# Token half by token half: the decode of chosen entries, and the first tile behind each norm

### What does this kernel compute?

```python
# first block, each layer
q = (xt @ w_query).reshape(T, 8, 2, 128)
scores = einsum('thpc,hpnc->thpn', q, sub_keys)          # 128 keys, two halves
top_s, top_i = top_k(scores, 16)
cand_s = top_s[:, :, 0, :, None] + top_s[:, :, 1, None, :]
cand_i = top_i[:, :, 0, :, None] * 128 + top_i[:, :, 1, None, :]
best_s, best_pos = top_k(cand_s.reshape(T, 8, 256), 16)
idx = take_along_axis(cand_i.reshape(T, 8, 256), best_pos)   # "decode"
gate = softmax(best_s)
y[t] = sum over the 128 chosen e of gate * gelu(x[t] . expert_u[e]) * expert_v[e]
# each sublayer of both blocks
h = layer_norm(ALPHA * h + sublayer(h)) ; the next sublayer begins with h @ w
```

### What does the change do?

- Decode: each token half is decoded, transposed and turned into one-hot rows by itself; the second half's transposes come after 14 matmuls of the fourth of the tiles that run beside the rows. These tiles are seven in place of six. A new table says behind which matmul each group of rows stands. The sum over 16 entries, one reduction, becomes four adds, each half as wide as the one before.
- Norm: the first tile's matmuls are cut into token halves of 128 columns, and the first half's stand ahead of the second half's transposes (not for the memory query tile, where both transposes come first).
- A second plain tile, in place of a split one, follows in both blocks' projections and in the second block's MLP; of the query tiles three are plain in place of two.
- The transform of a bias band, which stood between the two blocks, moves into the second block's projections.

```diff
-EARLY = 10
-PROJ_A, PROJ_B = 9, 10
+EARLY = 9
+PROJ_A, PROJ_B = 8, 9
 SPLIT_A = PROJ_A + 2 * PAIRS - BLK
 GATE_B = 11
-SPLIT_B = PROJ_B + GATE_B + 2 * MLP_PAIRS - 1
+SPLIT_B = PROJ_B + GATE_B + 2 * MLP_PAIRS - 2
...
-        def up_as_turned(pe, m, w, bank, release):
+        TURNED = [5, 6, 7, 0]
+
+        def turned_tile(pe, m, w, bank, turn=True, release=None):
+
+            for tt in range(TT):
+                if turn:
+                    pe_turn_x(pe, m - 1 if m else None, [tt])
+                for c in range(KC):
+                    pe.wait_ge(xt_ready, 2 * KC * m + (KC * tt + c + 1))
+                    if release is not None and tt == TT - 1 and c == KC - 1:
+                        release()
+                    for fb in range(2):
+                        at = fb * SEQ + tt * P
+                        last = nc.tensor.matmul(ps[bank][:, at:at + P], w[:, c, fb * P:(fb + 1) * P],
+                                                xT[:, c, tt * P:(tt + 1) * P], start=(tt == 0 and c == 0 and fb == 0),
+                                                stop=(c == KC - 1), skip_group_check=True)
+            return last
+
+        def second_tile(w, bank, release):
 
             for fb in range(2):
                 for c in range(KC):
-                    if fb == 0:
-                        pe.wait_ge(xt_ready, 2 * KC * m + (KC + c + 1))
-                    if fb == 1 and c == KC // 2:
+                    if fb == 0 and c == 3:
                         release()
                     last = nc.tensor.matmul(ps[bank][:, fb * SEQ:(fb + 1) * SEQ], w[:, c, fb * P:(fb + 1) * P],
                                             xT[:, c, :], start=(c == 0), stop=(c == KC - 1))
-            return last
+                    if fb == 0 and c == 3:
+                        last.then_inc(tile_done, 1)
+            last.then_inc(tile_done, 1)
...
-        FIRST_WQ = 2
+        FIRST_WQ = 3
...
+        GROUP_AT = [max(0, 3 * n - 6) for n in range(GROUPS // 2)] + \
+            [16 * 4 + 4 + 14 * n // 5 for n in range(GROUPS // 2)]
+        SECOND_ROWS = EARLY + 3
+
         def groups_ahead(at):
-            return min(GROUPS, (4 * at + 10) // 11)
+            return sum(g < at for g in GROUP_AT)
...
-            up_as_turned(pe, 2 * l, chunks(A_PROJ), 4, small_and_norm_read).then_inc(tile_done, 1)
+            turned_tile(pe, 2 * l, chunks(A_PROJ), 4)
+            arrived(pe, 1, l, A_PROJ + 1)
+            second_tile(chunks(A_PROJ + 1), 5, small_and_norm_read)
             pe.wait_ge(xl_ready, 2 * l + 1)
-            for j in range(1, 6):
+            for j in range(2, 6):
...
+            def turn_chosen(tt):
                 pe.wait_ge(chosen_ready, l * TT + (tt + 1))
                 for c in range(3):
                     last = nc.tensor.transpose(ps[tt][:, c * P:(c + 1) * P], chosen[:, tt, c, :], ident)
                 last.then_inc(sel_mm, 1)
+
+            for j in range(EARLY - 1):
+                early_up(j)
+            pe.wait_ge(key_ev, l * 8 + 8)
+            turn_chosen(0)
             early_up(EARLY - 1)
...
+                    if j == SECOND_ROWS and m == 14:
+                        turn_chosen(1)
...
+                if j == SECOND_ROWS:
+                    chosen_out(1)
...
-                    step.after(nc.vector.tensor_reduce(chosen[:, tt, s, :], hot, AX.X, ALU.add))
+                    for w in (8, 4, 2):
+                        step.after(nc.vector.tensor_tensor(hot[:, :, 0:w], hot[:, :, 0:w], hot[:, :, w:2 * w], ALU.add))
+                    step.after(nc.vector.tensor_tensor(chosen[:, tt, s, :], hot[:, :, 0], hot[:, :, 1], ALU.add))
...
+            base = l * (2 * GROUPS)
+            for tt in range(TT):
+                decode(tt)
...
-            carry_wait()
-            base = l * (2 * GROUPS)
-            with dve.Fori(0, GROUPS // 2) as i:
-                for b in range(2):
-                    one_hot(0, base, 2 * i, 16 * i + 8 * b, b)
+                carry_wait()
+                with dve.Fori(tt * GROUPS // 4, (tt + 1) * GROUPS // 4) as i:
+                    for b in range(2):
+                        one_hot(0, base, 2 * i, 16 * i + 8 * b, b)
...
+                if l == 0 and j == 6:
+                    pe.wait_ge(t_in, 16)
+                    for b in range(4):
+                        last = nc.tensor.matmul(ps[b][:, :], cs[:, CONST["flip"]],
+                                                band_in[:, 512 * b:512 * b + 512], start=True, stop=True)
+                    last.then_inc(t_flip, 1)
...
-            up_as_turned(pe, norm + 1, chunks(B_XQ), 4, lambda: norm_read(pe, norm + 1)).then_inc(tile_done, 1)
+            turned_tile(pe, norm + 1, chunks(B_XQ), 4, turn=False, release=lambda: norm_read(pe, norm + 1))\
+                .then_inc(tile_done, 1)
...
-            up_as_turned(pe, norm + 2, chunks(B_MLP), 4, lambda: norm_read(pe, norm + 2)).then_inc(tile_done, 1)
+            turned_tile(pe, norm + 2, chunks(B_MLP), 4)
+            arrived(pe, 2, l, B_MLP + 1)
+            second_tile(chunks(B_MLP + 1), 5, lambda: norm_read(pe, norm + 2))
```

More of the change, by code:

```diff
@@ L125, in close @@
         assert self.n == self.per_layer, f"{self.n} steps"
-DVE_A, DVE_B = 132, 117
+DVE_A, DVE_B = 144, 117
 def program(nc, stream, x_in, consts, table, scratch, out):
@@ L310, in pe_turn_x @@
                         pe.wait_ge(ln_half, n * 2 * TT + (2 * tt + g + 1))
+                    elif TURNED[2 * tt + g] == 0:
+                        pe.wait_ge(t_ev, 1)
                     for j in range(4):
                         c = 4 * g + j
-                        last = nc.tensor.transpose(ps[4 + 2 * tt + g][:, j * P:(j + 1) * P],
+                        last = nc.tensor.transpose(ps[TURNED[2 * tt + g]][:, j * P:(j + 1) * P],
                                                    x[:, tt, c * P:(c + 1) * P], ident)
@@ L698, in pe_up, with wide_bank, pe_up_wide @@
             ins.then_inc(tile_done, 1)
-        def wide_bank(j):
-            return 4 + 2 * (j % 2)
-        def pe_up_wide(pe, k, s, sums, i, j):
+        def wide_bank(j, flip):
+            return 4 + 2 * ((j + flip) % 2)
+        def pe_up_wide(pe, k, s, sums, i, j, flip=0):
             pe.wait_ge(lo_ready, 2 * s + 8 * i + (2 * j + 2))
@@ L736, in dve_wide_block @@
         def dve_wide_block(dve, block, l, k, s, g, factor, plain=0):
+            flip = plain // 2
+            if plain:
+                dve.sem_inc(u_sum, plain)
             for j in range(plain, 4):
@@ L739, in dve_wide_block @@
                 if j > plain:
[L740 to L743, removed]
+                    dve_sum(dve, block, l, k, 0, j - 1, flip)
             with dve.Fori(1, BLK // 4 - 1) as i:
@@ L746, in dve_wide_block @@
                     dve_low(dve, k, s, i, j)
-                    dve_sum(dve, block, l, k, i, j - 1)
+                    dve_sum(dve, block, l, k, i, j - 1, flip)
             for j in range(4):
@@ L757, in act_apply_sum, with act_wide_block @@
             nc.scalar.activation(h, h, func).then_inc(u_act, 1)
[L759 to L765, removed]
+        def act_wide_block(act, block, l, k, sums, func, plain=0):
+            for j in range(plain, 4):
+                act_high(act, block, l, k, 0, j, free=(plain > 0))
+                if plain == 0 and j >= 2:
                     act_apply_sum(act, sums, 0, j - 2, func)
+            for j in range(plain):
+                act_apply(act, block, l, k, 0, j, func)
             with act.Fori(1, BLK // 4) as i:
@@ L1211, in act_block1 @@
             act_split_x(act)
-            act_high(act, 1, l, A_PROJ, 0, 1, free=True)
+            for j in range(2, 4):
+                act_high(act, 1, l, A_PROJ, 0, j, free=True)
             act.wait_ge(lam_sum, l + 1)
@@ L1231, in act_block1 @@
             for j in range(6):
-                if j < 4:
+                if 2 <= j < 4:
                     act_high(act, 1, l, A_PROJ, 0, j + 2)
@@ L1324, in act_block1, with chosen_out @@
                         nc.scalar.activation(gexp[:, tt, :, :], gexp[:, tt, :, :], ACT.Exp).then_inc(g_exp, 1)
-            for tt in range(TT):
+            def chosen_out(tt):
                 act.wait_ge(sel_mm, l * TT + (tt + 1))
@@ L1375, in dve_block1 @@
             dve_split_x(dve, 2 * l)
-            for j in range(1, 3):
-                dve_low(dve, A_PROJ, l * SPLIT_A - 1, 0, j)
+            for j in range(2, 4):
+                dve_low(dve, A_PROJ, l * SPLIT_A - 2, 0, j)
             dve.wait_ge(lam_exp, l + 1)
@@ L1381, in dve_block1 @@
             step.after(nc.vector.tensor_tensor(neglam, neglam, smA[:, 1:2], ALU.subtract))
-            for j in range(3, 7):
-                dve_low(dve, A_PROJ, l * SPLIT_A - 1, 0, j)
+            for j in range(4, 7):
+                dve_low(dve, A_PROJ, l * SPLIT_A - 2, 0, j)
             def low_after(u):
                 if u == 0:
-                    dve_low(dve, A_PROJ, l * SPLIT_A - 1, 0, 7)
+                    dve_low(dve, A_PROJ, l * SPLIT_A - 2, 0, 7)
```

(78 more changed lines are left out.)

27 lines of the change are left out of this document (12 added, 15 removed).

### What did one profiled run look like?

The page is one execution under the profiler, slowest core; times in us unless marked ns, Lnnn a source line. Parts: engine busy times, 40 slices in busy tenths (PEclk is TensorE's granted clock), DMA queues, the critical chain, the costliest instruction groups (busy, mean ns, idle before and its releaser), DMA issues. The chain is left out here.

```text
span 3017.1 us, 50691 instructions
## 1 busy us (share of the span) xinstructions
PE 2921.2 (97%) x19226; PEld 2499.5 (83%) x19226; DVE 2024.4 (67%) x3838; ACT 1348.2 (45%) x2045; POOL 147.1 (5%) x76
## 2 busy tenths in 40 slices
PE   8999999999999999899999999999998999999898
PEld 7688888899888877888889988889876888887687
DVE  4489866788667647997678875774635666563666
ACT  4442444444444544334444444445534444552543
POOL 0052000000000004400000000010000001000000
PEclk9999999999999999999999999999999999999999
DMA  5243355544555524425554455554333555334454
GB/s 214 89 179 131 124 195 181 195 154 152 190 186 188 188 98 168 140 100 194 186 190 168 140 194 182 207 184 166 112 135 144 186 190 188 137 110 153 162 187 153
DMA packets 68019, 493.52 MB, mean 164 GB/s; under 512 B 7576, under 2 KB 7584, under 8 KB 8352
## 3 DMA queue, kind: packets, MB, share of 16 engines
q1 hardware_dynamic: 67568, 490.42, 45.0%
q0 software_dynamic: 304, 1.06, 0.1%
HBM read 490.39 MB, written 1.06 MB: 163 GB/s over the span
## 5 line engine op out<-in xcount | busy, mean ns | idle before, releaser
L860 ACT ACTIVATE tile_h<-ring 128x1024 fp32r<-128x1024 f32 x644 | 646.7, 1052 | 802.3 <-PE ps L791 442.3
L909 DVE TENSOR_TENSOR ring_l<-ring,tile_h 128x1024 fp32r<-128x1024 f32 x648 | 764.0, 1220 | 359.1 <-ACT tile_h L860 354.7
L711 PE MATMUL ps<-x_hl,tile_h 128*128 128x512 f32 x1504 | 530.2, 398 | 1.6 <-issue 1.6
L713 PE MATMUL ps<-x_hl,ring_l 128*128 128x256 f32 x1504 | 421.5, 280 | 0.0
L711 PEld LDWEIGHTS ps<-x_hl,tile_h 128*128 128x128 f32 x1504 | 282.5, 188 | 72.0 <-issue 2.3
L713 PEld LDWEIGHTS ps<-x_hl,ring_l 128*128 128x128 f32 x1504 | 283.8, 189 | 0.2
L789 PE MATMUL ps<-tile_h,w_odd 128*128 128x512 f32 x640 | 249.9, 391 | 4.0 <-DVE w_odd L933 4.0
L789 PE MATMUL ps<-tile_h,w_even 128*128 128x512 f32 x640 | 249.4, 390 | 3.6 <-DVE w_even L933 3.6
L790 PE MATMUL ps<-ring_l,w_odd 128*128 128x512 f32 x640 | 249.0, 389 | 0.0
L790 PE MATMUL ps<-ring_l,w_even 128*128 128x512 f32 x640 | 249.0, 389 | 0.0
L791 PE MATMUL ps<-tile_h,w_odd 128*128 128x512 f32 x640 | 249.0, 389 | 0.0
(11 more groups left out here) (340 smaller groups left out, 5872.5 us busy)
## 6 DMA issues: line engine op xcount, KB each, us to landing
ring<-stream SPq DMA_DIRECT2D x464, 1024.0 KB, 4.8
cs<-consts SPq DMA_DIRECT2D x1, 1712.5 KB, 8.5
x<-x_in SPq DMA_DIRECT2D x1, 1024.0 KB, 4.9
arena<-scratch POOLq DMA_DIRECT2D x1, 1024.0 KB, 7.7
out<-x SPq DMA_DIRECT2D x2, 512.0 KB, 2.6
tab<-table SPq DMA_DIRECT2D x1, 1.0 KB, 8.2
scratch<-arena POOLq DMA_DIRECT2D x1, 12.0 KB, 5.0
```

The costliest lines, as they stand in the source:

```text
L711: nc.tensor.matmul(both, uh[:, c, f], x_hl[:, :, c, :], start=(c == 0), stop=False, skip_group_check=True)
L713: ins = nc.tensor.matmul(bank[:, SEQ:2 * SEQ], ul[:, c, f], x_h[:, c, :], start=False, stop=(c == KC - 1), skip_group_check=True)
L860: nc.scalar.activation(tile_h[:, j % 2, n], slot(k + j)[:, n], ACT.Copy).then_inc(hi_ready, 1)
L909: nc.vector.tensor_tensor(low_of(k + j)[:, n], slot(k + j)[:, n], tile_h[:, j % 2, n].bitcast(F32), ALU.subtract).then_inc(lo_ready, 1)
```

### How long did it take before?

| | before |
|---|---|
| time, median of 3 runs | 3021.17 us (3020.09 to 3023.12) |
| the profiled execution's own time | 3018.93 us |
| its span | 3017.1 us |
| PE busy | 2921.2 us (97%) |
| PEld busy | 2499.5 us (83%) |
| DVE busy | 2024.4 us (67%) |
| ACT busy | 1348.2 us (45%) |

### What was predicted before the run?

TensorE was taken as the bound, busy 2921 of 3017 us. Norms, 17 to 18 us, and decode, 10 us, sum to 27 us, taken as 24: 2997 us, range 2986 to 3008; faster 0.88, within 0.2% 0.08.

### Did it help?

The kernel needs nearly the same time, 0.42% more.

| | before | after |
|---|---|---|
| time, median | 3021.17 us (3020.09 to 3023.12, 5 runs) | 3034.40 us (3032.19 to 3034.93, 5 runs) |
| span of the profiled execution | 3017.1 us | 3032.6 us |
| PE busy | 2921.2 us | 2933.4 us |
| DVE busy | 2024.4 us | 2002.4 us |
| ACT busy | 1348.2 us | 1332.4 us |

The change made the kernel slower, by 13.2 us: the ratio after to before is 1.0042, with a 95% interval of 1.0031 to 1.0054. The prediction, 2997 us, lies on the other side.

What follows compares the result with a forecast made beforehand.

Steps and rivals of the forecast that it cites:

- 17.5 us at the norms: Waits behind the norms: 2.5 us gained at each of five places, 3 at the start, 1 at each memory query tile.
- some of it handed back: Later stages return part of the 27 us summed from norms and decode, so 24 us was taken.
- half of the first tile runs inside the wait between the two halves' transposes: At the norms: about 3.5 us of matmuls run inside TensorE's wait of 2.80 us between the token halves' transposes.
- The second plain tile covers the wait for the first split tile: Behind the norms: it covers a wait of 1.26 us, costing 1.1 to 1.5 us more than the split tile replaced.
- The memory query tiles: Norm part at the two memory query tiles: 1 us gained at each.
- The decode: 5 us per layer: Decode of chosen entries: the wait of 7 to 8 us per layer goes, gaining 5 us per layer, 10 in all.
- cheaper sums: VectorE's decode: four sums of 2.29 us become chains of adds, an estimated 0.8 us cheaper each.
- earlier start: VectorE starts about 2.5 us earlier behind the norm, a gain counted in the decode part.
- less 1 to 2 us: Decode part: VectorE loses 1 to 2 us waiting for transposes.
- the clock stay full: TensorE's granted clock, 0.89 in the stretch with the decode's wait, should stay full.
- VectorE's own saving set the gain: Behind the decode's wait VectorE is as full as TensorE, so what VectorE saves sets the gain: 5 us per layer.
- The strongest other way: Slower, near 3030 us: TensorE stands for most of the second half's decode, over 10 us of unhidden matmuls; slower 0.04.

### Why was the prediction wrong?

The prediction took two gains, about 17.5 us at the norms and 10 us at the decode, and with some of it handed back 24 us in all. The kernel became 13.2 us slower.

**The step that failed: half of the first tile runs inside the wait between the two halves' transposes.** In the kernel before TensorE waited 2.8 us there, for VectorE, and 3.5 us of matmuls were to fill it. That needs the tile's weights, and the prediction never asked when they land. At the norm ahead of layer 1's projections the weight tile lands 7.7 us after the norm's first residual; the old order asked for it at 9.3 us, after both halves' transposes, and so never waited for it. The new order asks for it at about 4 us. The releaser of the old wait was read as the only thing that was missing, where it was only the last of two.

**Main cause of the measured outcome: at six places (the projections of both blocks and the first block's queries) TensorE now waits for a weight tile that hasn't arrived.** The waits behind the norms are 21.4 us in 6 pieces on the stream of weights, where they were 21.1 us in 9 on VectorE. With a tile that lies in the ring already in its place, and the same matmuls, the kernel took 3008.92 us, 25.5 us less than the kernel after and 0.38% less than before. And the new code puts that wait ahead of the first half's transposes, which need no weights: this alone cost 10.0 us by the medians (3024.42 us with the transposes moved ahead of it) and sends the second half's transposes from 8.0 to 13.75 us behind the residual.

So the change added matmuls and did not get the time that was to pay for them. TensorE stood idle for 95.9 us of the profiled execution before, 99.2 us after and 83.1 us with the weights at hand. Its busy time at full clock, estimated as the busy time less half of what ran at a granted clock of 0.50, is 2906.6 us before (2921.2 less half of 29.1), 2921.8 us after (2933.4 less half of 23.2) and 2920.2 us with the weights at hand (2922.3 less half of 4.1): some 14 to 15 us more work in both. With the weights at hand 12.8 us of idle time go and about 12.5 us that the lower clock cost; without them the idle time grows by 3.3 us and only about 3 us of clock come back.

TensorE's order is fixed by the program. The Trainium skill, "PSUM — Partial Sum Buffer", section "Engine vs sequencer instructions", says that matmuls start and complete in program order, and that ScalarE's and VectorE's queues are strictly first in, first out. The trace agrees: the eight transposes stood 3.68 us behind the weight tile's arrival, and started 3.6 us sooner behind the residual once they came ahead of that wait.

**The second plain tile covers the wait for the first split tile.** It moves that wait instead. ScalarE's rounding now begins with the third tile of the stream, for which it stood 5.69 us in layer 1's projections, with the finished first tile's copy behind it in its program; TensorE waited 5.87 us for this copy. With the copy put first, on top of the transposes first, the kernel took 3019.72 us in place of 3024.42. This stretch, from 139.3 to 147.3 us the largest loss, is where the order of the transposes mattered least: with them first it still took 146.8 us. With the weights at hand it took 143.4 us; by that trace TensorE still stood 6.34 us for the copy and ran on behind this wait at a granted clock of 0.50 (1026.20 to 1030.00). In layer 0's queries the third plain tile made ScalarE wait 5.93 us for the fourth, and VectorE's search for the top entries began 8 us later behind the norm. What this delay costs by itself was not measured apart.

**Where the step held: the MLP norms.** There the weights are in the ring. The first tile was through 13.9 us after the residual in place of 17.5, and the change at these two norms alone, on top of the decode part, took 7.0 us off (3014.06 against 3021.04 us): 3.5 us each by the medians, 2.2 by the profiled executions, where 2.5 was counted. The memory query tiles, counted at 1 us each, gave 0.3 us in each of the two memory stretches.

**The decode: 5 us per layer.** The wait of 7 to 8 us went, as said, and in layer 0 the granted clock rose from 0.89 to 1.00 in that stretch. But the decode part alone took 3021.04 us, a ratio of 1.0003 (0.9994 to 1.0013) to before. The prediction's own terms, 3.2 us from cheaper sums and 2.5 us from an earlier start, less 1 to 2 us, make 3.7 to 4.7 us, not 5, and none of them held its size. The sum as a chain of adds was taken to be 0.8 us cheaper and is 0.32 us cheaper (1.97 against 2.29 us), 1.3 us per layer with four sums in place of 3.2. And the loss behind it was put at 1 to 2 us per layer: TensorE now waits 3.3 us for chosen entries, 6.7 us for one-hot rows and 3.6 us more for the first down tile, in two layers, against 15.4 us that went, so all but 1.8 us came back. The earlier start hung on the norms: in the whole change VectorE's search in layer 0 starts 8 us later, not 2.5 us earlier. Nor did the clock stay full everywhere: in the decode part alone TensorE waits 2.29 us for the first down tile in both layers, and the granted clock in the 3 us behind that wait is 1.00 in layer 0 and 0.50 in layer 1. The prediction named the bound itself, VectorE as full as TensorE behind the decode (39.92 and 40.00 of 40 us), and let VectorE's own saving set the gain; that saving was put too high.

The Trainium skill, "VectorE: DVE Perf Modes", section "The perf-mode tier table (the rule you actually need)", gives bf16 tensor_tensor on SBUF twice the base rate and tensor_reduce only the base rate. The trace agrees: 1.23 us for a product of 2,048 elements, 2.29 us for a reduction over as many. The four adds, of 1,024, 512, 256 and 128 results, took 1.97 us together, so most of that lead is lost; why was not taken apart.

**The strongest other way.** The prediction put it at over 10 us of added matmuls that no wait hides and a stand for most of the second half's decode, near 3030 us. The time came out there, and half of the way to it is right: the matmuls grew by an estimated 15 us. The stand did not come: TensorE waits 0.35 us for the second half's entries and 1.81 us for its rows in each layer. And the added matmuls alone do not make the kernel slower: with the same matmuls and the weights at hand it took 3008.92 us, less than before.

**Left open.** With the transposes first and the copy first the kernel is level with before, and 11 us above the one with the weights at hand. By the profiled executions some 5.5 us of that are idle time of TensorE (88.6 against 83.1 us) and about 6 us the clock (17.0 against 4.1 us busy at 0.50). How these split between the waits of up to 2.4 us left at the six places, the later release of ring slots and the query stage was not taken apart.

### What carries over to other kernels?

A wait shows only the last thing that was missing. Before work is moved into a gap, look up when each of its inputs is there, the streamed weights too, by the first time that the old order asks for them; here 7.7 us after the norm against a gap that opened at 5 us. On an engine that runs in program order, put a wait directly ahead of the first instruction that needs it, and the copy that another engine waits for ahead of work that may stand for a DMA. And where two engines are both full behind a wait, its removal is worth no more than what the fuller one saves (here 1.9 and 0.6 us per layer of a wait of 7 to 8). When TensorE's busy time changes, look at its granted clock before you put the change down to more or less work.

### What did the runs show of the hardware?

PE's busy time is no count of its work: it also grows with the time at a lower granted clock. The same 19,450 matmul records show 2933.4 us busy in the kernel after and 2922.3 us with the weights at hand, where TensorE waits less. Busy time by stretch at the norm ahead of layer 1's projections, in the kernel after: right behind the wait of 3.68 us for the weight tile, and a little later:

```profile
core 0: us, PE busy (x) PEld busy (x) DVE busy (x) ACT busy (x) POOL busy (x), PEclk, DMA share, GB/s
1013.30:1016.30 3.00, 3.00 (x14) 2.90 (x15) 0.00 (x0) 1.85 (x6) 0.00 (x0) 0.50 0.66 259
1017.00:1024.15 7.15, 7.04 (x63) 6.80 (x62) 5.97 (x10) 4.68 (x11) 0.07 (x1) 1.00 0.00 0
```

The same norm with the weights at hand, from the first transposes to the end of the first tile:

```profile
1003.14:1012.82 9.68, 9.46 (x81) 8.98 (x82) 8.51 (x16) 7.24 (x18) 0.07 (x1) 1.00 0.51 210
```

PEclk is the granted clock: 0.50 (1.2 GHz, the lower of its two levels) behind the wait, 1.00 (2.4 GHz) later and throughout where there was no wait for weights. The pieces behind a wait are the longer ones accordingly: the eight transposes took 1.97 us at 0.50 and 1.04 us at 1.00; with the transposes moved ahead, the 32 matmuls of half a tile took 5.39 us right behind a wait of 2.48 us, the first 3 us of them at 0.50, and 3.84 us at 1.00. In the kernel after the clock was 0.50 behind five of the six waits for a weight tile. So a wait on the path cost more than its own length, and a table of waits understates it: against the kernel with the weights at hand, the kernel after shows 16.1 us more idle time and, as an estimate (half of 23.2 less 4.1 us busy at 0.50), 9.5 us lost to the clock.
